# RWKV projection: gate before value, and the bonus fed from the slab's own buffer

### Which function is being tuned?

```python
def heads(t):
    return t.reshape(t.shape[:-1] + (RWKV_HEADS, RWKV_HEAD)).astype(jnp.float32)
...
k_dir = k[:, :, None].astype(jnp.float32) * (1.0 + (icl - 1.0) * p['rwkv_k_a'][j].astype(jnp.float32))
r_h, v_h, k_h, w_h, a_h = heads(r), heads(v), heads(k_dir), heads(decay), heads(icl)
...
bonus = (jnp.sum(r_h[:, :, None] * k_h * p['rwkv_r_k'][j].astype(jnp.float32), axis=-1, keepdims=True)
         * v_h[:, :, None]).sum(axis=2).reshape(b, s, D_INNER)
out = ((y + bonus) * jax.nn.silu(g.astype(jnp.float32))).astype(h.dtype)
```

### What does the change do?

Gate is projected before value. The gate's products and stores happen in the third stage. In the fourth, the value slab is copied to its evacuation buffer and stored to DRAM for the scan, and the bonus reads the value from that buffer; the loads of values are gone. The last slab's bonus is made as a copy of the sums and one product over the whole slab. The gate product of slab 6 stands inside the transition to the values, that of slab 7 behind it, and the store of gate 7 stands ahead of the first load of keys and receptances in the queue's program.

```diff
-RWKV_MATS = (("decay", 4, 1), ("rate", 5, 1), ("key", 1, NB), ("receptance", 0, NB), ("value", 2, NB), ("gate", 3, NB))
+RWKV_MATS = (("decay", 4, 1), ("rate", 5, 1), ("key", 1, NB), ("receptance", 0, NB), ("gate", 3, NB), ("value", 2, NB))
...
     first = [0, 1, 2, 10, 18, 26]
-    KEY, RCP, VAL, GATE = first[2:]
-    raw = lambda n: g.slab[:, n % 2] if n < GATE + 2 else g.big[0][:, 3 + n % 2, 0:D]
+    KEY, RCP, GATE, VAL = first[2:]
+    copies = lambda n: n + 1 if n < GATE else n + 1 - NB
+    raw = lambda n: g.slab[:, n % 2] if n < VAL + 2 else g.big[0][:, 3 + n % 2, 0:D]
     turned = [first[m] + i for m in (3, 4, 5) for i in range(2)]
...
-    rates_in = dict(zip([*range(RCP + 3, RCP + 7), *range(VAL + 1, VAL + 5), VAL + 6], range(NB + 1)))
-    rates_in.update({GATE + b: NB + b + 1 for b in range(NB - 1)})
+    rates_in = dict(zip([*range(RCP + 3, RCP + 7), *range(GATE + 1, GATE + 5), GATE + 6], range(NB + 1)))
+    rates_in.update({VAL + b: NB + b + 1 for b in range(NB - 1)})
     ring = []
...
-            def load_v(b):
-                sp.wait_ge(stored[b % 2], 16 * (9 + b // 2))
-                if b >= 2:
-                    sp.wait_ge(bonus_ok, CH * (b - 1))
-                else:
-                    sp.wait_ge(xs_ok, 3 * NB + 3 * b + 5)
-                sp.dma_start(tiled(back[b % 2][2]), blocks(b, A_V)).then_inc(v_in[b % 2], 16)
-
             def store_gate(b):
...
             def store_bonus(b):
-                sp.wait_ge(bonus_ok, 3 * (b + 1))
+                if b < NB - 1:
+                    sp.wait_ge(bonus_ok, CH * (b + 1))
+                else:
+                    sp.wait_ge(last_ok, 1)
                 sp.dma_start(g.bonus[b], bonus[b % 2]).then_inc(bonus_st[b % 2], 16)
...
             for n in range(1, W_RWKV):
-                if 2 < n <= GATE:
+                if 2 < n <= VAL:
                     slab(n + 1)
-                elif n > GATE and n + 2 < W_RWKV:
+                elif n > VAL and n + 2 < W_RWKV:
                     slab(n + 2)
...
                     store_kk(n - RCP + NB - 3)
-                if n == VAL + 5:
+                if n == GATE + 5:
                     load_up(1)
-                if n == GATE:
+                if GATE < n <= VAL:
+                    store_gate(n - GATE - 1)
+                if n == VAL:
                     load_kr(0)
-                    load_v(0)
-                    slab(GATE + 2)
+                    slab(VAL + 2)
                     load_kr(1)
-                    load_v(1)
-                elif n > GATE:
-                    b = n - GATE
+                elif n > VAL:
+                    b = n - VAL
                     if b + 1 < NB:
                         load_kr(b + 1)
-                    store_gate(b - 1)
-                    if b + 1 < NB:
-                        load_v(b + 1)
                     store_bonus(b - 1)
...
             store_bonus(NB - 1)
-            store_gate(NB - 1)
             for s in range(2):
...
                 pe.wait_ge(low_ok, n - 2)
-                if n > GATE + 1:
-                    pe.wait_ge(silu_ok, n - GATE - 1)
+                if GATE <= n - 2 < VAL:
+                    pe.wait_ge(silu_ok, n - 2 - GATE + 1)
                 else:
-                    pe.wait_ge(copied, n - 1)
+                    pe.wait_ge(copied, copies(n - 2))
                 w_high, w_low = g.stage_r[:, s, 0:D], g.slab_r[:, s]
-                fresh, last = n in (KEY + 1, RCP, VAL, GATE), n == first[m] + NB - 1 and m < 5
+                fresh, last = n in (KEY + 1, RCP, GATE, VAL), n == first[m] + NB - 1 and m < 5
                 for k in range(NB):
...
                 b = (n - KEY) % NB
-                arr = (A_K, A_R, A_V)[(n - KEY) // NB]
+                arr = (A_K, A_R, None, A_V)[(n - KEY) // NB]
                 e = evac[n % 2]
                 act.wait_ge(proj_done, n + 1)
-                if n >= KEY + 2:
+                if n in (VAL, VAL + 1):
+                    act.wait_ge(silu_st[b % 2], 64)
+                elif n >= VAL:
+                    act.wait_ge(stored[n % 2], 16 * (NB + b // 2))
+                    act.wait_ge(bonus_ok, CH * (b - 1))
+                elif n >= KEY + 2:
                     act.wait_ge(stored[n % 2], 16 * (n // 2 - 1))
...
                 A.copy(as3(e), slot_view(g.ps[:, 3 * (n % 2):3 * (n % 2) + 3, :])).then_inc(copied, 1)
-                act.wait_ge(copied, n + 1)
+                act.wait_ge(copied, copies(n))
                 act.dma_start(blocks(b, arr), tiled(e)).then_inc(stored[n % 2], 16)
...
                 if b < 2:
-                    act.wait_ge(stored[n % 2], 16 * 12)
+                    act.wait_ge(stored[n % 2], 16 * NB)
                 else:
...
                 copy_out(RCP + b)
-            high_slab_of(VAL + 1)
+            high_slab_of(GATE + 1)
             for b in range(NB):
...
                     turn(5)
-                elif VAL + b in rates_in:
+                elif GATE + b in rates_in:
                     for c in range(CH):
-                        rates(rates_in[VAL + b], c)
+                        rates(rates_in[GATE + b], c)
                 elif b == 5:
...
                     A.copy(lora_high[1], lora[1]).then_inc(lora_high_ok, 1)
-                copy_out(VAL + b)
+                gate(b)
             for b in range(NB):
...
                         if b == c == 0:
-                            high_slab_of(GATE + 1)
-                gate(b)
+                            high_slab_of(VAL + 1)
+                copy_out(VAL + b)
             for s in range(2):
                 act.wait_ge(rate_st[s], 16 * 16)
+                act.wait_ge(stored[s], 16 * 12)
...
                 dve.wait_ge(sum_mm, CH * b + c + 1)
-                if c == 0:
-                    dve.wait_ge(v_in[b % 2], 16 * (b // 2 + 1))
                 if c == 0 and b >= 2:
                     dve.wait_ge(bonus_st[b % 2], 16 * (b // 2))
-                V.tensor_tensor(bonus[b % 2][:, chunk(c)], g.ps[:, bank(("sum", b, c)), 0:CW], back[b % 2][2][:, chunk(c)],
-                                op=ALU.mult).then_inc(bonus_ok, 1)
+                out, sums = bonus[b % 2][:, chunk(c)], g.ps[:, bank(("sum", b, c)), 0:CW]
+                if b == NB - 1:
+
+                    V.tensor_copy(out, sums).then_inc(bonus_ok, 1)
+                    return
+                if c == 0:
+                    dve.wait_ge(copied, copies(VAL + b))
+                V.tensor_tensor(out, sums, evac[b % 2][:, chunk(c)], op=ALU.mult).then_inc(bonus_ok, 1)
...
                         unit_keys(NB - 2)
+                    elif m == 3:
+                        transition(m + 1, lambda k: None)
                     else:
-                        transition(m + 1, lambda k: None)
+
+                        def gate_between(k):
+                            if k == 2:
+                                gated(NB - 2)
+                        transition(m + 1, gate_between)
+                        gated(NB - 1)
                     continue
...
                     if b:
-                        gated(b - 1)
                         high_slab_of(n + 1)
...
                     high_slab_of(n + 1)
+                if m == 4 and b:
+                    gated(b - 1)
                 if n == RCP + 2:
...
                     low_lora(0)
-                if n == VAL + 5:
+                if n == GATE + 5:
                     split_up(1)
                     low_lora(1)
-                if n == VAL + NB - 2:
+                if n == GATE + NB - 2:
                     dve.wait_ge(rate_mm, 2 * CH * NB)
...
                 bonuses(NB - 1, c)
-            gated(NB - 1)
             dve.wait_ge(bonus_ok, CH * NB)
-            dve.wait_ge(silu_ok, NB)
+            dve.wait_ge(copied, copies(W_RWKV - 1))
+            V.tensor_tensor(bonus[1], bonus[1], evac[1], op=ALU.mult).then_inc(last_ok, 1)
+            dve.wait_ge(last_ok, 1)
```

More of the change, by code:

```diff
@@ L420, in phase_rwkv_project @@
     rate_sb = [g.x[:, 4 + i, :] for i in range(2)]
-    back = [[g.big[1][:, 2 + 3 * i + k, :] for k in range(3)] for i in range(2)]
+    back = [[g.big[1][:, 2 + 3 * i + k, :] for k in range(2)] for i in range(2)]
     prod = [kk[1], g.big[0][:, 0, :]]
@@ L468, in phase_rwkv_project @@
         up_high_ok, up_ok, lora_high_ok, lora_ok = sem("up_high_ok", "up_ok", "lora_high_ok", "lora_ok")
-        slab_in, stored, rate_st, kk_st, silu_st, bonus_st, kr_in, v_in = [
+        slab_in, stored, rate_st, kk_st, silu_st, bonus_st, kr_in = [
             [sem(f"{n}{i}") for i in range(2)]
-            for n in ("slab_in", "stored", "rate_stored", "kk_stored", "silu_stored", "bonus_stored", "kr_in", "v_in")]
+            for n in ("slab_in", "stored", "rate_stored", "kk_stored", "silu_stored", "bonus_stored", "kr_in")]
+        last_ok = sem("last_ok")
         block = ctx.enter_context(nc.Block())
@@ L478, in slab @@
             def slab(n):
-                if n >= GATE + 2:
+                if n >= VAL + 2:
```

(12 more changed lines are left out.)

### Where does the old version spend its time?

One profiled execution on the slowest core, in us unless ns is written; L12 is line 12 of the kernel. 1 busy time (PEld: TensorE's weight loads), 2 busy tenths in 40 slices (PEclk: granted clock), 3 DMA queues, 4 the chain that ended last, 5 costly groups with the idle time before them and its releaser, 6 DMA issues. The chain is left out here.

```text
span 4688.3 us, 137401 instructions
## 1 busy us (share of the span) xinstructions
PE 4258.9 (91%) x61184; PEld 3665.6 (78%) x61184; DVE 2696.7 (58%) x4665; ACT 1887.8 (40%) x3496; POOL 4.6 (0%) x10
## 2 busy tenths in 40 slices
PE   6999979999997899999998999889999789999978
PEld 2888768888885799766668899877988678888858
DVE  5433547777775654355556433466425577777755
ACT  5333225545554432355554000154332245555542
POOL 0000000000000000000000000000000000000000
PEclk8999989999999999899999999999999899999989
DMA  7444773333325132100000221112446733333341
GB/s 294 150 123 123 223 225 87 98 83 97 87 80 192 63 84 56 51 1 2 1 10 28 95 95 68 57 52 82 117 139 195 236 110 89 98 85 96 85 183 63
DMA packets 542442, 480.77 MB, mean 103 GB/s; under 512 B 29344, under 2 KB 500640, under 8 KB 534176
## 3 DMA queue, kind: packets, MB, share of 16 engines
q1 hardware_dynamic: 411040, 405.91, 27.3%
q10 hardware_dynamic: 130816, 66.07, 5.2%
HBM read 337.94 MB, written 128.71 MB: 100 GB/s over the span
## 5 line engine op out<-in xcount | busy, mean ns | idle before, releaser
L647 PE MATMUL ps<-big_r,stage_r 128*128 128x384 f32 x2976 | 641.3, 350 | 19.1 <-DVE big_r L908 17.7
L647 PEld LDWEIGHTS ps<-big_r,stage_r 128*128 128x128 f32 x2976 | 522.6, 190 | 75.7 <-issue 27.0
L2508 PE MATMUL ps<-big_r,w_out 128*128 128x384 f32 x2304 | 417.8, 341 | 36.5 <-DVE w_out L2624 36.2
L2508 PEld LDWEIGHTS ps<-big_r,w_out 128*128 128x128 f32 x2304 | 407.7, 191 | 44.9 <-DVE w_out L2624 39.2
L647 PE MATMUL ps<-big_r,w_slab_r 128*128 128x384 f32 x1488 | 341.4, 337 | 0.0
L370 PE MATMUL ps<-big_r,stage_r 128*128 128x384 f32 x1536 | 311.7, 337 | 13.2 <-DVE big_r L357 13.2
L2230 DVE TENSOR_REDUCE extra<-ps 128x1 f32<-128x1152 f32 (+1 forms) x144 | 177.6, 1234 | 205.0 <-PE ps L2135 205.0
L370 PEld LDWEIGHTS ps<-big_r,stage_r 128*128 128x128 f32 x1536 | 270.7, 189 | 27.7 <-issue 26.7
L1491 ACT COPY arena<-ps 128x512 f32<-128x512 f32 x288 | 168.9, 587 | 253.4 <-PE ps L1294 252.9
L647 PEld LDWEIGHTS ps<-big_r,w_slab_r 128*128 128x128 f32 x1488 | 268.2, 189 | 0.0
L1645 DVE COPY_PREDICATED arena<-arena,ps 128x128 f32<-128x128 uint32 x720 | 192.9, 325 | 116.6 <-PE ps L1282 115.5
(11 more groups left out here) (259 smaller groups left out, 8087.5 us busy)
## 6 DMA issues: line engine op xcount, KB each, us to landing
w_slab<-in_w SPq DMA_DIRECT2D x138, 512.0 KB, 3.7
scan_in<-x_resid ACTq DMA_DIRECT2D x112, 576.0 KB, 5.9
arena<-scan_in SPq DMA_DIRECT2D x144, 320.0 KB, 3.8
arena<-scan_in SPq DMA_DIRECT2D x288, 128.0 KB, 3.8
arena<-scan_in SPq DMA_DIRECT2D x48, 576.0 KB, 7.5
arena<-scan_in SPq DMA_DIRECT2D x144, 192.0 KB, 4.0
arena<-in_w_ada SPq DMA_DIRECT2D x24, 1024.0 KB, 5.8
x_resid<-in_w_ada SPq DMA_DIRECT2D x24, 1024.0 KB, 4.9
```

The source lines that it names most:

```text
L647: mm = pe.matmul(g.ps[:, 3 * s + c, 0:CW], w[:, k * P:(k + 1) * P], x[:, k, chunk(c)], start=k == i == 0, stop=k == NB - 1 and i == 2)
L2508: mm = pe.matmul(g.ps[:, bank(i, b), 0:wide[i]], w[:, b, k * P:(k + 1) * P], r, start=k == j == 0, stop=k == NB - 1 and j == 2)
```

### How fast was the old version?

| what | value |
| --- | --- |
| time, median of 3 runs | 4685.58 us (4680.41 to 4693.78) |
| profiled execution, its own time | 4690.08 us |
| span of its trace | 4688.3 us |
| TensorE busy (matmul) | 4258.9 us, 91% |
| VectorE busy | 2696.7 us, 58% |
| ScalarE busy | 1887.8 us, 40% |
| DMA | 480.77 MB, mean 103 GB/s |
| slab matmuls on high parts, line 647 | 641.3 us busy in 2976, 19.1 us idle before them |
| slab matmuls on low parts, line 647 | 341.4 us busy in 1488 |

### Faster or slower?

The kernel needs nearly the same time, 0.32% more.

The changed kernel takes 4703.15 us (median of 6 runs, 4695.56 to 4708.70), the kernel before 4686.63 us in its runs beside it. The ratio is 1.0032 with a 95% interval of 1.0022 to 1.0042: 0.32% slower, 15.0 us of 4686.63 by this ratio (the two medians differ by 16.5 us). The profiled span is 4700.5 us against 4688.3.

The account below looks back on a forecast made before the run. The prediction took TensorE as the bound in the projection's last stage. Its terms, -11 (late stall), +12 (early stall) and +1 us, gave 4687.6, say 4688 us, no change; range 4672 to 4704 us.

Parts of the forecast that it names:

- both large terms: Last projection stage: the early stall grows, 12 us in both calls; the late stall loses about 11 of 14.7 us.
- The slower case: Burst delays the second load pair, bonuses hold TensorE 11 us per call, late stall stays: 4708 us; slower overall 0.30.
- delayed burst: Last stage's beginning: gate store, two load pairs, weight slab and rate stores at once; first pair lands near 3580 us.
- the late wait: TensorE's longer stall late in each call's last stage, 5.8 and 8.9 us before; most was expected to go.
- The early term: Shorter stall at the last stage's beginning grows 3 to 11 us per call, 6 likely, 12 in both.
- Its chain: Early stall: loads queued behind the last gate store slip to about 3572 us, delaying first product, rate sum and bonuses.
- The gain: Late in the last stage: eight fewer 576 KB value loads per call take about 11 of 14.7 us off in both calls.
- two stalls per call: TensorE's two stalls in the last stage, both ending with ScalarE's rate sigmoids, together 10.1 and 13.2 us.
- The end of each call: Stays within 1 us: a bonus product in place of the gate product, and one value store beside it.

### Why was the prediction right on the change's cost and wrong on its gain?

- The forecast was 4688 us, no change likeliest, in a range of 4672 to 4704; the kernel took 4703.15 us, 0.32% slower, at the range's upper end. It lies 0.85 us inside the range, as both large terms missed toward slower. The slower case that the forecast named, 4708 us, had a delayed burst, bonuses that hold TensorE for 11 us per call, and the late wait left standing. The burst came and most of the late wait stayed, but the bonuses held TensorE in the first call alone.
- **The main cause: the late loads.** The change put a store that waits for VectorE's last gate product ahead of the first loads of keys and receptances in SyncE's program. In the second call the store left at 3573.9 us, and the loads right behind it at 3574.3 instead of 3552.7. Ahead of that the DMA engines were almost idle (share 0.01 over 12 us), and then everything came at once (0.89 over 26 us). With this store moved behind the loads, and all else of the change kept, the kernel took 4689.2 us (ratio to before 1.0002 instead of 1.0032). With the old kernel's loads held back to 3567.7 us, and nothing of the change, it took 4706.0 us (ratio 1.0029). So late loads are enough for the loss, and without them there is none. VectorE's work adds to it, by making the store later and by itself: with the gate products of the last two slabs cut to one column and the store left where the change put it, the kernel took 4698.1 us (1.0015).
- **The early term was seen and came out a little small.** It was forecast as 6 us likely per call, 3 to 11 possible, 12 in both. From the last stage's second group of rate matmuls to the second sum over the heads the trace has 32.65 us instead of 23.90 in the first call (499.65 to 532.30 against 499.82 to 523.72) and 29.72 instead of 22.74 in the second (3570.55 to 3600.27 against 3566.95 to 3589.69): 8.8 and 7.0 us, 15.7 in both.
- **Its chain was partly another.** The forecast ran it through VectorE's late products, rate sum and first bonuses, and took the rate sum for what lets ScalarE go on. That was a misreading: in the trace of the kernel before, too, a store is named as what released ScalarE. ScalarE went on there at 3582.61 us, 8.3 us after it had issued the stores of the rates before (3574.34), while the rate sum had ended at 3575.70. After the change the rate sum of the second call was over by 3586.84 (3585.49 plus 1.35), but ScalarE went on only at 3593.18, when the rate stores had landed: they took 13.9 us beside the loads, 8.0 with the loads moved forward. So the size of this term came out close by another path than the one forecast. In the first call the bonuses held TensorE too, for 4.5 us, as forecast.
- **The gain was the step that failed.** The forecast took about 11 of the 14.7 us of the late wait off, because eight value loads per call go. The late wait went from 14.7 to 11.8 us, 2.9 less. Taking the value loads out of the old kernel and nothing else gave 4691.7 us, ratio 1.0004: nothing. With the gate store moved behind the loads and all else of the change kept, the late waits were 5.4 and 7.3 us, and the kernel was no faster than before. The late wait is made by the scan's head, 1.57 MB per call put into the queue at one place ahead of the next slabs' own loads: without those loads the old kernel was 0.32% faster, and 3.6 us of waits behind the first sum were left. In the slabs ahead TensorE was busy for all of 48 us at a DMA share of 0.93 before (3612 to 3660 us) and for all of 58 us at 0.75 after (3600 to 3658 us). A busy share that held nobody up was not a price, and removing from it bought nothing.
- **The small terms.** The forecast named two stalls per call and left out a third, 3.4 us at the second group of rate matmuls; it became 2.7 us in each call. The transition to the last stage cost about 0.7 us in the second call: the rate matmuls behind it came at 3570.55 instead of 3566.95, 3.6 us later, of which 2.9 was there when the second projection's phase began (3139.72 against 3136.85). The forecast had named a gate product of 1.36 us inside this transition. The end of each call moved by at most 0.6 us: from the last sum to the scan's start 7.07 and 7.78 us became 7.62 and 7.61 (652.34 less 645.27 and 3715.21 less 3707.43 before, 656.62 less 649.00 and 3726.01 less 3718.40 after), as forecast within 1 us.
- Sum by the terms: 15.7 for the early part, -2.9 for the late wait, about 1 for the transitions and ends is 14 us; the runs say 15.0 by their ratio, the two profiled spans 12.2. The forecast's terms were 12, -11 and 1.

The forecast let the rate stores, which ScalarE starts, and the loads, which SyncE starts, meet in one burst. The Trainium skill, "DMA: Bandwidth & Descriptors", section "Issuing engines are not separate DMA queues", says that transfers started by ScalarE and SyncE run on the same 16 DMA engines and interleave. The runs agree with that: ScalarE's rate stores took 13.9 us from their issue to the release of the waiting sigmoids with SyncE's loads beside them, and 8.0 us with these loads moved ahead.

### What carries over to other kernels?

Before a store goes into an in-order queue, ask what it waits for and which loads stand behind it: here one store's place was worth 14 us, and it showed as a window with an almost idle DMA share (0.01) right ahead of a full one (0.89). Price removed traffic by the wait that it ends, not by its bytes: here 9.4 MB of value loads were worth nothing, and 3.1 MB in a burst ahead of a slab's own loads cost 15 us. And read from the row itself what ended a wait: here it named a store where the forecast had a sum on VectorE.

### What did the runs show of the hardware that was not expected?

A wait of TensorE cost more than its length here. Right behind the changed kernel's four waits at the sums (4.9 to 9.9 us), two sum matmuls take 1.62 us, and 0.81 us at the next sum, a few microseconds later. The granted clock from 3593.9 us, the end of the wait of 9.9 us, to 3597.2 is 0.50, the level of 1.2 GHz; from 3597.9 to 3600.0, and on to 3658 us with no wait, it is 1.00, the level of 2.4 GHz. From the first sum to the next rate matmuls it is 3.97 us behind that wait (3593.90 to 3597.87) and 2.32 us after the next sum (3600.27 to 3602.59), so about 1.6 us is added to the wait itself.

Shorter waits had less behind them. In the kernel before without the scan's head, behind waits of 0.4, 0.9 and 2.3 us, the two sums took 0.88 to 0.89 us. Behind waits of 2.8 to 4.3 us it varied: 0.88 and 1.17 us in that kernel (4.2 and 4.3 us), 1.49 us in the kernel before without its value loads (2.8 us), 1.62 and 1.18 us in the kernel before (4.3 us both times). What decides between them the runs don't show.
